# mLSTM stage: the root as logarithm and exponential, one activation table loaded ahead, VectorE restores x block by block, sample heads and head transposes placed later

**Profile.** One profiled execution on the slowest core, in us unless ns is written; L12 is line 12 of the kernel. 1 busy time (PEld: TensorE's weight loads), 2 busy tenths in 40 slices (PEclk: granted clock), 3 DMA queues, 4 the chain that ended last, 5 costly groups with the idle time before them and its releaser, 6 DMA issues.

```text
span 2742.9 us, 42436 instructions
## 1 busy us (share of the span) xinstructions
PE 2617.5 (95%) x16925; PEld 2443.0 (89%) x16925; DVE 1131.1 (41%) x2070; ACT 605.3 (22%) x1308; POOL 804.7 (29%) x433
## 2 busy tenths in 40 slices
PE   8999479999999999999999998998989999999998
PEld 8999466899999999999777777777989999999998
DVE  4446642522222222254645435457662222223224
ACT  3003541200110011021233333452221011101113
POOL 1005500333333333323000001334643333333330
PEclk9999789999999999999999999999999999999999
DMA  3124201211111111111000002883211111111111
GB/s 96 47 70 145 82 25 39 69 47 47 46 46 46 46 46 46 46 46 35 20 20 20 19 0 75 276 280 101 58 58 47 47 46 46 46 46 46 46 31 62
DMA packets 191165, 168.60 MB, mean 61 GB/s; under 512 B 16036, under 2 KB 180134, under 8 KB 186829
## 3 DMA queue, kind: packets, MB, share of 16 engines
q1 hardware_dynamic: 172926, 115.33, 14.3%
q0 software_dynamic: 7584, 41.98, 4.4%
q10 hardware_dynamic: 10551, 9.83, 1.1%
HBM read 157.97 MB, written 9.36 MB: 61 GB/s over the span
## 4 chain that ended last, share of the span: by engine, by line
PE 87%; DVE 7%; issue 2%; ACT 2%; PEld 1%; DMA 1%; DVEq 0%; ACTq 0%; PEldq 0%; SPq 0%
PE psum L1997 26%; PE psum L2013 26%; PE psum L509 9%; PE psum L1835 8%; PE psum L2037 3%; PE psum L2200 3%; PE psum L2163 2%; PE psum L2290 2%; PE psum L2212 1%; PE psum L2235 1%; DVE M L1626 1%; PE psum L2153 1%; DVE Zr L432 1%; DVE G L1422 1%; DVE M L440 1%
## 5 line engine op out<-in xcount | busy, mean ns | idle before, releaser
L1513 DVE TENSOR_TENSOR X<-psum,X 128x344 f32<-128x344 f32 x384 | 197.7, 516 | 472.6 <-PE psum L2013 472.6
L1997 PE MATMUL psum<-Gr,Mr 128*128 128x344 f32 x1536 | 368.7, 322 | 8.9 <-DVE Zr L432 8.9
L2013 PE MATMUL psum<-Zr 128*128 128x344 f32 x2304 | 365.9, 320 | 1.2 <-DVE X L1513 1.2
L2013 PE MATMUL psum<-Zr,Mr 128*128 128x344 f32 x2304 | 365.7, 320 | 0.0
L1997 PE MATMUL psum<-Gr,Zr 128*128 128x344 f32 x1536 | 365.4, 320 | 0.0
L2013 PEld LDWEIGHTS psum<-Zr 128*128 128x128 f32 x2304 | 363.4, 188 | 1.5 <-DVE X L1513 1.5
L2013 PEld LDWEIGHTS psum<-Zr,Mr 128*128 128x128 f32 x2304 | 363.5, 188 | 0.0
L1037 ACT ACTIVATE Zr<-M 128x344 fp32r<-128x344 f32 x192 | 94.4, 492 | 1180.1 <-DVE M L1501 1180.1
L777 POOL TENSOR_TENSOR Mr<-W,ones 128x1024 fp32r<-128x1024 f32 x72 | 138.4, 1922 | 586.1 <-PE psum L1997 216.9
L777 POOL TENSOR_TENSOR Zr<-W,ones 128x1024 fp32r<-128x1024 f32 x75 | 144.3, 1925 | 516.5 <-PE psum L2013 232.9
L1997 PEld LDWEIGHTS psum<-Gr,Mr 128*128 128x128 f32 x1536 | 267.6, 189 | 9.8 <-DVE Zr L432 9.5
(11 more groups left out here) (366 smaller groups left out, 3564.7 us busy)
## 6 DMA issues: line engine op xcount, KB each, us to landing
W<-in_w_up SPq DMA_DIRECT2D x64, 512.0 KB, 4.1
W<-in_w_down SPq DMA_DIRECT2D x64, 512.0 KB, 3.5
W<-in_w_in SPq DMA_DIRECT2D x26, 512.0 KB, 4.0
W<-in_w_out SPq DMA_DIRECT2D x20, 512.0 KB, 4.1
Z<-in_x_prompt SPq DMA_DIRECT2D x8, 512.0 KB, 6.6
M<-kq_scratch ACTq DMA_DIRECT2D x8, 512.0 KB, 4.6
out_y_p<-Z SPq DMA_DIRECT2D x8, 512.0 KB
M<-decay_scratch SPq DMA_DIRECT2D x6, 512.0 KB, 3.8
```

Source lines behind the costliest of these rows:

```text
L1513: dve.tensor_tensor(x[:, m, blk(b)], bank[v % DBANKS][:, 0:TB], x[:, m, blk(b)], ALU.add)\
L1997: mm = pe.matmul(bank[v % DBANKS][:, 0:TB], w[:, k, :], r[:, k, blk(b)], start=(k == 0 and c == 0), stop=(k == KD - 1 and c == 2))
L2013: mm = pe.matmul(bank[v % DBANKS][:, 0:TB], w[:, k, :], r[:, k, blk(b)], start=(k == 0 and c == 0), stop=(k == KH - 1 and c == 2))
```

**Timings so far.**

| what | value |
|---|---|
| median of 3 runs | 2746.64 us (2744.07 to 2746.75) |
| profiled execution, its own time | 2744.74 us |
| profiled execution, span | 2742.9 us |
| TensorE busy | 2617.5 us, 95% of the span |
| VectorE busy | 1131.1 us, 41% |
| ScalarE busy | 605.3 us, 22% |
| GpSimd busy | 804.7 us, 29% |
| phase 3 with the pooled products, by the chain of waits | 285.3 to 392.3 us |
| granted TensorE clock, 291 to 322 us, and 342 to 352 us | 0.71 and 0.84 |
| granted TensorE clock, 392 to 503 us | 1.00 |

**Task.**

```python
z = h @ p['w_in0']                                   # q, k, v, output gate, pooled channels, gates
...
def step(carry, inp):                                # one chunk of 128 tokens
    ...
    s = jnp.einsum('bhtk,bhsk->bhts', qc, kc) * w_intra
    num = jnp.einsum('bhts,bhsv->bhtv', s, vc) + w_inter[..., None] * jnp.einsum('bhvk,bhtk->bhtv', c, qc)
    den = jnp.sum(s, axis=-1) + w_inter * jnp.einsum('bhk,bhtk->bht', n, qc)
    h = num / jnp.maximum(jnp.abs(den), jnp.exp(-m_t))[..., None]
    ...
    c_new = w_old[..., None, None] * c + jnp.einsum('bhs,bhsv,bhsk->bhvk', w_tok, vc, kc)
...
hm = head_norm(hm, p['mlstm_norm']) * o_gate
hp, new_buf = pool_mix(u, pool_buf, pos0, p['pool_w'], p['pool_scale'])
y = jnp.concatenate([hm, hp], axis=-1) @ p['w_out0']
```

**Modification.** Six things, by engine. ScalarE takes 1/root as Ln and then Exp with scale -0.5, where it took Sqrt and VectorE a reciprocal; a table set that holds both is loaded at the end of phase 2; and in its chunk the root stands ahead of the weighted keys. GpSimd's share of `restore` goes to VectorE, which restores each block behind that block's last eviction. VectorE's `sample_heads` of the last sequence moves from phase 2 into phase 3, and the later steps of the sample heads are spread over the first two chunks (in bank 7, where they lay in banks 3 and 4). VectorE's chunk multiplies older heads by the gate (`heads`) after `weigh` and `columns`, where it did so before `denominators`. TensorE transposes the heads of chunk n-2 after the scores of n+1, where it transposed those of n-1 at the chunk's end.

```diff
 # GpSimd, end of phase 2
-            pool.wait_ge(sem("dense_mm"), NB * (OUT0 - IN0))
-            pool.tensor_tensor(x[:, KD // 2:, blk(NB - 1)], gxh[:, KD // 2:, blk(NB - 1)].bitcast(F32),
-                               xl[:, KD // 2:, blk(NB - 1)].bitcast(F32), ALU.add)
 # ScalarE
             sample_store(NS - 1)
+            act.preload_act_table_set("natural_log_exp_and_others")
             phase_end(act, 2)
...
             def deviation(n):
                 act.wait_ge(sem("ml_var"), n + 1)
-                act.activation(hsd, hvar, ACT.Sqrt, bias=epsc[:, 0:1]).then_inc(sem("ml_sd"), 1)
+                act.activation(hsd, hvar, ACT.Ln, bias=epsc[:, 0:1]).then_inc(sem("ml_sd"), 1)
+                act.wait_ge(sem("ml_sd"), n * 2 + 1)
+                act.activation(hrs, hsd, ACT.Exp, scale=-0.5).then_inc(sem("ml_sd"), 1)
             def chunk(n, s):
...
                     exponentials(n + 1, 1 - s)
-                    weighted_keys(n + 1, 1 - s)
                 if not isinstance(n, int) or n >= 1:
                     deviation(n - 1)
+                if not isinstance(n, int) or n + 1 < NC:
+                    weighted_keys(n + 1, 1 - s)
...
             stage(0)
-            act.wait_ge(sem("sh_v"), 3)
-            act.activation(scol[:, 3:4], scol[:, 9:10], ACT.Sqrt, bias=epsc[0:HC, 0:1]).then_inc(sem("sg_exp"), 1)
             exponentials(0, 0)
             weighted_keys(0, 0)
             stage(1)
+            act.wait_ge(sem("sh_v"), 3)
+            act.activation(scol[:, 3:4], scol[:, 9:10], ACT.Ln, bias=epsc[0:HC, 0:1]).then_inc(sem("sg_exp"), 1)
+            act.wait_ge(sem("sg_exp"), 4)
+            act.activation(scol[:, 11:12], scol[:, 3:4], ACT.Exp, scale=-0.5).then_inc(sem("sg_exp"), 1)
 # VectorE, phase 2
-                if v > NB * (OUT0 - IN0) - NB:
-                    restore(dve, slice(0, KD), b - 1)
+                if v >= NB * (OUT0 - IN0) - NB:
+                    restore(dve, slice(0, KD), b)
...
-            sample_heads(NS - 1)
-            restore(dve, slice(0, KD // 2), NB - 1)
             phase_end(dve, 2)
 # VectorE, phase 3
             def normalised(n):
-                dve.wait_ge(sem("ml_sd"), n + 1)
-                dve.reciprocal(hrs, hsd).then_inc(sem("ml_rs"), 1)
-                dve.wait_ge(sem("ml_rs"), n * 2 + 1)
+                dve.wait_ge(sem("ml_sd"), n * 2 + 2)
                 dve.tensor_tensor(hsc, hrs, hrec, ALU.mult).then_inc(sem("ml_rs"), 1)
...
             def chunk(n, s):
                 if n >= 1:
                     new_state(n - 1, 1 - s)
-                if n >= 2:
-                    heads(n - 2)
-                if n >= 1:
                     denominators(n - 1)
                 if n + 1 < NC:
                     weigh(n + 1, 1 - s)
                 if n + 2 < NC:
                     columns(n + 2, s)
+                if n >= 2:
+                    heads(n - 2)
                 if n >= 1:
                     normalised(n - 1)
             columns(0, 0)
+            sample_heads(NS - 1)
...
+            weigh(0, 0)
+            columns(1, 1)
             dve.wait_ge(sem("sh_t"), 1)
...
+            chunk(0, 0)
+            dve.wait_ge(sem("sg_exp"), 5)
...
+            chunk(1, 1)
             dve.wait_ge(sem("o_gate"), 8)
             dve.wait_ge(sem("sh_t"), 2)
...
-            weigh(0, 0)
-            columns(1, 1)
-            for n in range(NC):
+            for n in range(2, NC):
                 chunk(n, n % 2)
 # TensorE, phase 3
             def chunk(n, s):
                 if not isinstance(n, int) or n + 1 < NC:
                     scores_and_transposes(n + 1)
+                if not isinstance(n, int) or n >= 2:
+                    head_transposes(n - 2)
                 products(n, s)
                 numerators(n, s)
-                if not isinstance(n, int) or n >= 1:
-                    head_transposes(n - 1)
...
+            chunk(0, 0)
             pe.wait_ge(sem("sh_v"), 4)
-            pe.transpose(bank[4][:, 0:HC], sb3[:, 0, :], ident[0:HC, 0:HC]).then_inc(sem("sh_t"), 1)
-            pe.wait_ge(sem("prep_v"), PREP_ALL)
-            pe.wait_ge(sem("sh_v"), 5)
-            for s in range(2):
-                chunk(s, s)
+            pe.transpose(bank[7][:, P:P + HC], sb3[:, 0, :], ident[0:HC, 0:HC]).then_inc(sem("sh_t"), 1)
+            chunk(1, 1)
...
-            pooled(range(0, 6))
+            pooled(range(0, 2))
+            head_transposes(NC - 2)
+            pooled(range(2, 6))
             head_transposes(NC - 1)
```

More of the change, by code:

```diff
@@ L1414, in normalised @@
             def normalised(n):
-                dve.wait_ge(sem("ml_sd"), n + 1)
-                dve.reciprocal(hrs, hsd).then_inc(sem("ml_rs"), 1)
-                dve.wait_ge(sem("ml_rs"), n * 2 + 1)
+                dve.wait_ge(sem("ml_sd"), n * 2 + 2)
                 dve.tensor_tensor(hsc, hrs, hrec, ALU.mult).then_inc(sem("ml_rs"), 1)
-                dve.wait_ge(sem("ml_rs"), n * 2 + 2)
+                dve.wait_ge(sem("ml_rs"), n + 1)
                 wait(dve, "ml_ht", n)
@@ L1449, in _ @@
                .then_inc(sem("sh_v"), 1)
+            weigh(0, 0)
+            columns(1, 1)
             dve.wait_ge(sem("sh_t"), 1)
-            dve.bn_stats(st6[0:HC, 0, :], bank[3][0:HC, 0:P]).then_inc(sem("sh_v"), 1)
+            dve.bn_stats(st6[0:HC, 0, :], bank[7][0:HC, 0:P]).then_inc(sem("sh_v"), 1)
             dve.wait_ge(sem("sh_v"), 2)
             dve.bn_aggr(scol[:, 8:10], st6[0:HC, 0, :]).then_inc(sem("sh_v"), 1)
[L1454 to L1457, removed]
+            chunk(0, 0)
+            dve.wait_ge(sem("sg_exp"), 5)
+            dve.tensor_scalar(sb3[:, 0, :], bank[7][0:HC, 0:P], scol[:, 8:9], scol[:, 11:12], ALU.subtract, ALU.mult)\
                .then_inc(sem("sh_v"), 1)
+            chunk(1, 1)
             dve.wait_ge(sem("o_gate"), 8)
             dve.wait_ge(sem("sh_t"), 2)
-            dve.tensor_tensor(z[:, 0:4, SEQ:T], bank[4][:, 0:HC].rearrange("p (h b) -> p h b", h=H), z[:, 12:16, SEQ:T], ALU.mult)\
-               .then_inc(sem("sh_v"), 1)
-            weigh(0, 0)
-            columns(1, 1)
-            for n in range(NC):
+            dve.tensor_tensor(z[:, 0:4, SEQ:T], bank[7][:, P:P + HC].rearrange("p (h b) -> p h b", h=H), z[:, 12:16, SEQ:T], ALU.mult)\
+               .then_inc(sem("ml_h"), 1)
+            for n in range(2, NC):
                 chunk(n, n % 2)
@@ L1917, in head_transposes @@
                 pe.wait_ge(sem("ml_ap"), n + 1)
-                wait(pe, "ml_h", n)
+                pe.wait_ge(sem("ml_h"), n + 1)
                 for h in range(H):
@@ L1925, in chunk @@
                     scores_and_transposes(n + 1)
+                if not isinstance(n, int) or n >= 2:
+                    head_transposes(n - 2)
                 products(n, s)
                 numerators(n, s)
-                if not isinstance(n, int) or n >= 1:
-                    head_transposes(n - 1)
             scores_and_transposes(0)
             pe.wait_ge(sem("sh_v"), 1)
-            pe.transpose(bank[3][0:HC, 0:P], svp, ident).then_inc(sem("sh_t"), 1)
+            pe.transpose(bank[7][0:HC, 0:P], svp, ident).then_inc(sem("sh_t"), 1)
+            pe.wait_ge(sem("prep_v"), PREP_ALL)
+            chunk(0, 0)
             pe.wait_ge(sem("sh_v"), 4)
-            pe.transpose(bank[4][:, 0:HC], sb3[:, 0, :], ident[0:HC, 0:HC]).then_inc(sem("sh_t"), 1)
-            pe.wait_ge(sem("prep_v"), PREP_ALL)
-            pe.wait_ge(sem("sh_v"), 5)
-            for s in range(2):
-                chunk(s, s)
+            pe.transpose(bank[7][:, P:P + HC], sb3[:, 0, :], ident[0:HC, 0:HC]).then_inc(sem("sh_t"), 1)
+            chunk(1, 1)
             with pe.Fori(1, NC // 2 - 1) as i:
@@ L1961, in _ @@
             pe.wait_ge(sem("ml_state"), NC)
-            pe.wait_ge(sem("ml_h"), NC)
+            pe.wait_ge(sem("ml_h"), NC + 1)
             for h in range(H):
```

**Effect.** The kernel now needs 0.84% less time.

| | before | after |
|---|---|---|
| median | 2745.92 us (4 runs) | 2724.14 us (2719.86 to 2727.07, 4 runs) |
| ratio, 95% interval | | 0.9916 [0.9901, 0.9931] |
| profiled execution: time, span | 2744.74, 2742.9 us | 2724.61, 2722.8 us |
| first staging of keys on ScalarE (phase 3 starts) | 285.33 us | 281.76 us |
| first matmul of the output projection | 392.31 us | 369.38 us |

The kernel became faster by 0.8%. The ratio in the table is not the quotient of the two medians, which is 0.9921 and lies in the same interval. In the profiled executions the stage gave 19.4 us, the end of phase 2 another 3.6, and the rest of the program took 2.8 us more: 20.1 us of span.

The account below looks back on a forecast made before the run. No engine was full: TensorE, VectorE and ScalarE took turns, 10.2 us a steady chunk. Gains of 16 (steady chunks), 3 (first chunks), 4 (first numerators) and 3 us (phase 2's end) sum to 26 us: 2720 us, between 2711 and 2731.

Parts of the forecast that it names:

- The table loads go, and ScalarE falls to 5.3 us.: Steady chunk: both 1.28 us table loads go, taking ScalarE from 7.3 to about 5.3 us with one small activation more.
- The prediction's way to no gain: Ln and Exp each still load a table per chunk, loads return ahead of weighted keys, GpSimd's pooling holds VectorE: about 2750 us.
- Transposing two chunks back lets the engines overlap.: Steady chunk: TensorE no longer waits for the normalising just done, so three engines overlap; 10.2 us becomes about 6.9.
- end of phase 2, restores: End of phase 2: one block's restore, without GpSimd alongside, lies behind the last eviction instead of 5.51 us and half a block: 3 us.
- up to the first state update: Start of phase 3: first numerators no longer stand behind the sample heads and a table load, 4 us gained.
- first chunk with GpSimd's pooling: First chunks, where VectorE's normalising stretches to 8.31 us beside GpSimd's pooling, which stays: only 3 us gained.
- the five chunks after it: Five steady chunks, each 3.3 us shorter through overlapping engines: 16 us gained.
- last chunk and tail: End of the stage: the tail with the pooled products stays, so no gain was counted.
- the rest of the program: After the stage: TensorE's dense work keeps the gain, with no further change counted.
- about 6.9 us with some waiting: Steady chunk's forecast length after the change, set by VectorE or TensorE: 3.3 us less than before.
- The 6.8 us of VectorE that the forecast started from: VectorE's busy time in a steady chunk of the kernel before, from which the change takes one reciprocal.
- What follows is TensorE's dense work, which keeps it.: After the stage: dense TensorE work follows and preserves the forecast sum of 26 us.

**Why the prediction was right, and where a term was off.**

The forecast was 2720 us (2711 to 2731); 2724.14 us were measured, a gain of 21.8 us instead of 26.

**The main cause.** Before, one chunk's work went around a ring: VectorE normalises the heads, TensorE transposes them and only then makes scores, key and value transposes and products, ScalarE scales keys into the buffer that those products have just read, loads a table, takes the root, and VectorE normalises again. The chain of the kernel before, one round (L1920 head transposes, L1882 scores, L1903 products, L979 keys, L990 load and root, L1422 normalise):

```profile
342.16 1.11 PE psum L1920 x4
343.27 1.71 PE psum L1882 x8
...
346.04 0.91 PE psum L1903 x8
...
347.23 0.88 ACT G L979 x3
...
349.42 0.31 ACT M L990
...
350.18 2.03 DVE G L1422 x4
```

A round took 10.1 us while no engine was busy for more than 7.3 of it. The change opens the ring, and VectorE then bounds most chunks. This is shown by undoing: with TensorE's head transposes put back alone the stage (from the first staging of keys to the first matmul of the output projection) grew by 2.2 us, with ScalarE's root put behind the keys again alone by 1.5, with both together by 10.1 us (2735.73 us in all), and one round took 9.96 us again. The 10.1 us all came back in the five chunks behind the first. The stage gained 19.4 us in all, so the ring is about half of it. Of the rest, 6.0 us lie ahead of those five chunks; they stayed when the ring was closed again, and taking out the table loads alone, in the kernel before, gave 4.7 us there.

The granted TensorE clock is not the cause, though it rose. Over the five chunks its mean was 0.83 before, partly at 2.4 and partly at 1.2 GHz, and 0.91 after. But with Sqrt and its table loads put back into the changed kernel the mean was 0.82, and the five chunks took 37.3 us, against 51.1 before and 38.2 after. The clock does belong to the length of the closed ring: with the table loads alone taken out, one round at 1.00 took 8.5 us, and two rounds at 0.83 took 10.1 and 10.2.

**"The table loads go, and ScalarE falls to 5.3 us."** The loads did go, 13 before and none after in the stage. The forecast's own rows give 7.3 us less two loads of 1.28 plus an activation of 0.2, about 5.0 and not 5.3; with the loads alone taken out ScalarE was busy 4.9 us in a steady chunk. It was worth nothing beside the rest: with the Sqrt, its reciprocal and 13 loads of 1.28 us put back into the changed kernel it took 2722.51 us, and the stage 86.96 us against 87.62. In the old order removing the loads alone gave 7.6 us of the stage (2741.24 us), but two steady rounds stayed at 10.1 and 10.2 us: the load's 1.3 us went, normalising took 3.0 us instead of 2.0 beside more of GpSimd's work, and TensorE's part 0.5 us more. The two gains do not add: whoever opens the ring no longer needs the other. The prediction's way to no gain was that Ln and Exp still load tables in every chunk, with the loads returning ahead of the keys. The trace has no such loads, and the run with 13 loads put back shows that they alone would not have taken the gain away. The Trainium skill, in "ScalarE: Activation LUTs" (Table sets: the hidden batching unit), says that logarithm and exponential share one set and need one load. The trace agrees: one load at 280.38 us and none after it in the stage.

**"Transposing two chunks back lets the engines overlap."** Half right. TensorE's move opens the ring, but in the changed kernel the root ahead of the keys keeps it open too, with the transposes put back (2728.06 us in all, against 2724.14). In the kernel before, the root moved ahead by itself left three steady chunks at 9.9 to 10.1 us (2738.50 us in all): in the chain it still stood behind ScalarE's copy of the values and a table load. That the load makes this difference is not shown, since VectorE's order and the sample heads differ between these two kernels as well.

**The sum, term by term** (between state updates in the two traces):

| term | forecast | measured |
|---|---|---|
| end of phase 2, restores | 3 us | 3.6 us |
| up to the first state update | 4 us | 3.3 us |
| first chunk with GpSimd's pooling | 3 us | 2.7 us |
| the five chunks after it | 16 us | 12.9 us |
| last chunk and tail | 0 us | 0.5 us |
| the rest of the program | 0 us | -2.8 us |

**The term that was mis-sized** is the chunk of "about 6.9 us with some waiting". The five chunks took 8.09, 9.26, 6.78, 8.33 and 5.72 us, 7.6 on average. VectorE bounds four of them, as forecast: it was busy 36.2 of the 38.2 us. In the third, the chain runs through ScalarE's keys and staging and TensorE, and VectorE waits 0.8 us. But VectorE's instructions become longer when GpSimd works. The timeline of the changed kernel, VectorE and GpSimd:

```profile
340.45 3.08 DVE L1421 TENSOR_SCALAR G<-G,M 128x128 f32<-128x128 f32 x4
...
348.15 1.12 DVE L1421 TENSOR_SCALAR G<-G,M 128x128 f32<-128x128 f32 x4
...
340.44 1.27 POOL L757 TENSOR_TENSOR G<-M,cst 128x512 f32<-128x512 f32 x1 [2.67 <-PE psum L1912]
341.66 1.28 POOL L759 TENSOR_TENSOR G<-Z,M 128x512 f32<-128x512 f32 x1
```

The same four instructions take 1.12 us alone and 3.08 us when two GpSimd instructions (1.27 and 1.28 us) run beside them. Over the five chunks this lengthening comes to 8.3 us (2.0 us twice at the normalising, 4.3 us at short instructions of 128x4), 1.7 us a chunk; without it the average would be 6.0 us. The 6.8 us of VectorE that the forecast started from held a normalising of 2.0 us, so only 0.9 us a chunk of it. The other 0.75 us a chunk is about what the average lies above 6.9 us. That GpSimd is the cause is read from the overlap; a run without its work was not made. The Trainium skill, in "SBUF — State Buffer" (SBUF: two separate sides), calls the port pair that the two engines share an exclusive lock for a whole instruction, taken by a VectorE instruction in a 2-port mode, or with two inputs in SBUF against a GpSimd instruction that reads SBUF. The trace agrees with a lock: two of the four instructions took 1.33 and 1.31 us, each ending 0.1 us behind one of GpSimd's two, and the other two 0.33 us. In which mode they ran no run here shows.

**"What follows is TensorE's dense work, which keeps it."** It kept the 22.9 us of the stage's end up to the attention's output projection. There the same 275 matmuls took 43.1 us before, at a granted clock of 0.96, and 46.2 us after, at 0.89. The code there is the same in all kernels, and the time from the stage's end to the program's end lay between 2346.5 and 2357.2 us over the eight profiled executions, in no relation to the edit. It is not put down to the change.

**What to carry to other kernels.**

When no engine is full, follow the chain of waits around until it meets itself, and write down that ring: its length is the period, and what stands off it has no price. A ring can be opened at more than one link, so undo cuts in pairs before crediting one of them; each alone looks free. Price a table load by the wait that it stands in: here taking the loads out gave 7.6 us in the old order, and putting them back cost nothing in the new one. And look for what fills the time that an instruction on the ring gives back: without the load two steady rounds still took 10.1 and 10.2 us, as the normalising then ran beside more of GpSimd's work.

**What the runs showed of the hardware.**

The granted TensorE clock differs between executions in a stretch of identical code. In front of it TensorE did the same work in the executions compared here (173 matmuls, busy 27.2 us of 30.4 before and after). The first 24 matmuls after VectorE's long sums in the attention's output projection (L2290), windows of before and of after:

```profile
1917.00:1921.30 4.30, 4.30 (x29) 4.23 (x29) 1.39 (x4) 0.00 (x0) 0.00 (x0) 1.00 0.23 69
```

```profile
1893.50:1897.80 4.30, 4.30 (x20) 4.23 (x21) 1.39 (x4) 0.00 (x0) 0.00 (x0) 0.70 0.26 76
```

At 1.00, all of it at 2.4 GHz, the 24 matmuls took 3.96 us; at 0.70, partly at 1.2 GHz, they took 5.52 us. Over the eight kernels' profiles three executions had 3.96 us here and five 5.51 to 5.53. The three had the shortest times from the stage's end to the program's end (2346.5 to 2350.6 us against 2353.4 to 2357.2). A gain of a few microseconds is better read from the stage in the trace than from the whole time.
